# Routing of a mixture of experts: fewer rank products, raw rows of the third tile, tables behind the first gather

## The diff under test

The third tile's rows are transposed raw, as soon as the residual is added and before the second tile's logits, and its logits are scaled by the reciprocal root afterwards; its normalised rows are written by VectorE after the mask. The ranks of all tiles come from three products, signalled apart from the counts, which go to another bank. Ranks keep their offset of one. Exponentials are masked and summed before the ranks are read, and the rest of the tables is made behind the first selection. The transpositions of `p` go from the middle of the loop to behind the router's logits. In a pair, the scatter of the last tile goes behind the transpositions of the hidden rows and of the next gathered rows, and the transposition of the scatter weights behind those of the second expert.

```diff
@@ -681,16 +681,19 @@
                 act.wait_ge(h_ready, 2 * tt + 2)
                 norm(1, tt, acc[:, tt, :], x3[:, tt, :])
 
-            act.wait_ge(xn_ready, 2 * TT)
-            a(acc[64:128, 2, 0:512], acc[0:64, 2, 512:1024], ACT.Copy).then_inc(folded, 1)
-
             def gather_act(n):
                 act.wait_ge(gath_done, n + 1)
                 a(xs, bank[2][:, :], ACT.Copy).then_inc(xs_ready, 1)
 
 
+            for k in range(2):
+                act.wait_ge(pTt_done, k + 1)
+                a(pT[:, k, :], bank[k][:, 0:NT], ACT.Copy).then_inc(pT_ready, 1)
             act.wait_ge(rl_ready, 1)
             a(exw.rearrange("p t e -> p (t e)"), exw.rearrange("p t e -> p (t e)"), ACT.Exp).then_inc(rl_ready, 1)
+            act.wait_ge(xn_ready, 2 * TT)
+            act.wait_ge(xT_done, 6 + 2 * TT)
+            a(acc[64:128, 2, 0:512], acc[0:64, 2, 512:1024], ACT.Copy).then_inc(folded, 1)
             gather_act(0)
 
             act.wait_ge(rl_done, TT)
@@ -721,9 +724,6 @@
 
             with act.Fori(0, MID) as p:
                 pair_act(p)
-            for k in range(2):
-                act.wait_ge(pTt_done, k + 1)
-                a(pT[:, k, :], bank[k][:, 0:NT], ACT.Copy).then_inc(pT_ready, 1)
             for n in range(6):
                 w = TW[n // 2]
                 act.wait_ge(pj_done, n + 1)
@@ -1071,19 +1071,23 @@
                         dve.wait_ge(shifted, 1)
                         V.tensor_tensor(A, A, x3[0:64, 2, 512:1024], ALU.add).then_inc(h_ready, 1)
                     else:
-                        if tt == 2:
-                            dve.wait_ge(shifted, 1)
                         V.tensor_tensor(A, A, bank[4 + (2 * tt + hf) % 4][0:w, :], ALU.add).then_inc(h_ready, 1)
                 if tt == 2:
                     hnT_evac(1, 1, gffn)
-                rms(1, tt, acc)
-            hnT_evac(1, 2, gffn)
+                    hnT_evac(1, 2, gffn)
+                    root(1, 2)
+                else:
+                    rms(1, tt, acc)
 
 
             for tt in range(TT):
                 w = TW[tt]
                 dve.wait_ge(rl_done, max(tt + 1, 2))
-                link(V.tensor_tensor(lg[0:w, tt, :], bank[6 + tt // 2][0:w, 32 * tt:32 * tt + 32], brb[0:w, :], ALU.add))
+                rl = bank[6 + tt // 2][0:w, 32 * tt:32 * tt + 32]
+                if tt < 2:
+                    link(V.tensor_tensor(lg[0:w, tt, :], rl, brb[0:w, :], ALU.add))
+                else:
+                    link(V.scalar_tensor_tensor(lg[0:w, tt, :], rl, rstd[0:w, 2:3], brb[0:w, :], ALU.mult, ALU.add))
                 link(V.max(mtop[:, tt, :], lg[:, tt, :]))
 
             def bce(x_):
@@ -1099,8 +1103,14 @@
             link(V.tensor_tensor(msk, msk, eqm, ALU.mult))
             link(V.tensor_tensor(msk, msk, gtm, ALU.add))
             link(V.memset(msk[64:128, 2, :], 0.0))
+            dve.sem_inc(mask_ready, 1)
             V.tensor_tensor(exw, lg, bce(mtop[:, :, 0:1]), ALU.subtract).then_inc(rl_ready, 1)
-            dve.sem_inc(mask_ready, 1)
+            V.tensor_scalar(x3[:, 2, :], acc[:, 2, :], rstd[:, 2:3], None, ALU.mult).then_inc(xn_ready, 1)
+            link(V.memset(rk[:, :, NE:NE + 2], -1.0))
+            link(V.memset(wt[:, :, NE:NE + 2], 0.0))
+            dve.wait_ge(rl_ready, 2)
+            link(V.tensor_tensor(exw, exw, msk, ALU.mult))
+            link(V.reduce_sum(mcol[:, 4:7].unsqueeze(2), exw, AX.X))
             def p_evac(n):
                 dve.wait_ge(pw_done, n + 1)
                 V.tensor_copy(p_all, bank[4][:, 0:384]).then_inc(pw_ready, 1)
@@ -1130,18 +1140,15 @@
 
 
             dve.wait_ge(rank_done, 1)
-            link(V.memset(rk[:, :, NE:NE + 2], -1.0))
-            link(V.tensor_scalar(rk[:, :, 0:NE], bank[5][:, 0:96].rearrange("p (t e) -> p t e", t=TT), 1.0, None, ALU.add))
-            link(V.tensor_tensor(rk[:, :, 0:NE], rk[:, :, 0:NE], msk, ALU.mult))
-            link(V.tensor_scalar(rk[:, :, 0:NE], rk[:, :, 0:NE], -1.0, None, ALU.add))
+            link(V.scalar_tensor_tensor(rk[:, :, 0:NE], bank[5][:, 0:96].rearrange("p (t e) -> p t e", t=TT), 1.0, msk, ALU.add, ALU.mult))
             select(0)
             hot(0)
 
-            cntb = bank[5][:, 96:128]
+            cntb = bank[7][:, 0:32]
+            dve.wait_ge(rank_done, 2)
             link(V.tensor_scalar(nov, cntb, float(SLOTS), None, ALU.is_gt))
             for r in range(2, 5):
-                link(V.tensor_scalar(ind, cntb, float(SLOTS * r), None, ALU.is_gt))
-                link(V.tensor_tensor(nov, nov, ind, ALU.add))
+                link(V.scalar_tensor_tensor(nov, cntb, float(SLOTS * r), nov, ALU.is_gt, ALU.add))
             link(V.tensor_tensor_scan(cinc, ones[:, 0:NE], nov, 0.0, ALU.mult, ALU.add))
             link(V.tensor_scalar(ind, cinc, c("pidx"), None, ALU.is_le))
             link(V.reduce_sum(opass[:, 0:1], ind, AX.X))
@@ -1153,12 +1160,8 @@
             link(V.tensor_scalar(dtab[:, 0:EXTRA], ident[:, 0:EXTRA], opass[:, 0:1], None, ALU.mult))
             V.tensor_scalar(dtab[:, EXTRA:2 * EXTRA], ident[:, 0:EXTRA], opass[:, 1:2], None, ALU.mult).then_inc(tab_made, 1)
 
-            dve.wait_ge(rl_ready, 2)
-            link(V.tensor_tensor(exw, exw, msk, ALU.mult))
-            link(V.reduce_sum(mcol[:, 4:7].unsqueeze(2), exw, AX.X))
             link(V.tensor_scalar(mcol[:, 4:7], mcol[:, 4:7], 1e-30, None, ALU.max))
             link(V.reciprocal(mcol[:, 4:7], mcol[:, 4:7]))
-            link(V.memset(wt[:, :, NE:NE + 2], 0.0))
             link(V.tensor_tensor(wt[:, :, 0:NE], exw, bce(mcol[:, 4:7].unsqueeze(2)), ALU.mult))
 
             V.tensor_copy(selw[:, :, 0, 0:NE], wt[:, :, 0:NE]).then_inc(selw_ready, 1)
@@ -1265,11 +1268,14 @@
 
             def transposes(r, tt, extra=None):
 
-                if r == 2 and tt < 2:
+                raw = r == 2 and tt < 2 or r == 1 and tt == 2
+                if r == 1 and tt == 2:
+                    pe.wait_ge(h_ready, 6)
+                elif r == 2 and tt < 2:
                     pe.wait_ge(acc_add, extra * 5 + (5 * NR + 2 + min(2 * (tt + 1), 5)))
                 else:
                     pe.wait_ge(xn_ready, TT * r + tt + 1 if r < 2 else 2 * TT + 1)
-                rows_ = acc if r == 2 and tt < 2 else x3
+                rows_ = acc if raw else x3
                 for b in range(2):
                     if tt == 2:
                         pe.wait_ge(hnT_ready, 6 * r + b + 1)
@@ -1550,21 +1556,20 @@
             out_tile(2)
             transposes(1, 1)
             logits(0)
+            transposes(1, 2)
             logits(1)
-            transposes(1, 2)
-
             logits(2)
 
+            pe.wait_ge(ple_full, 32)
+            for k in range(2):
+                for tt in range(TT):
+                    w = TW[tt]
+                    last = tr(bank[k][:, tt * P:tt * P + w], p_tok[0:w, tt, k * P:k * P + P], ident[0:w, 0:w])
+                last.then_inc(pTt_done, 1)
+
             def ple_proj():
-                pe.wait_ge(ple_full, 32)
-                for k in range(2):
-                    for tt in range(TT):
-                        w = TW[tt]
-                        last = tr(bank[k][:, tt * P:tt * P + w], p_tok[0:w, tt, k * P:k * P + P], ident[0:w, 0:w])
-                    last.then_inc(pTt_done, 1)
                 pe.wait_ge(ple_full, 48)
                 pe.wait_ge(acc_add, 2 + 5 * MID)
-                pe.wait_ge(pT_ready, 2)
                 for n in range(6):
                     tt, hf = n // 2, n % 2
                     w = TW[tt]
@@ -1576,12 +1581,12 @@
                 pe.wait_ge(pj_ready, 6)
 
             pe.wait_ge(mask_ready, 1)
-            tri = c("triu")
-            for tt in range(TT):
-                for s in range(tt + 1):
-                    mm_(bank[5][:, 32 * tt:32 * tt + 32], tri if s == tt else ones, msk[:, s, :], start=s == 0, stop=s == tt)
+            m96 = msk.rearrange("p t e -> p (t e)")
+            mm_(bank[5][:, 0:96], c("triu"), m96, start=True, stop=False)
+            mm_(bank[5][:, 32:96], ones, m96[:, 0:64], start=False, stop=False)
+            mm_(bank[5][:, 64:96], ones, m96[:, 0:32], start=False, stop=True).then_inc(rank_done, 1)
             for s in range(TT):
-                last = mm_(bank[5][:, 96:128], ones, msk[:, s, :], start=s == 0, stop=s == TT - 1)
+                last = mm_(bank[7][:, 0:32], ones, m96[:, 32 * s:32 * s + 32], start=s == 0, stop=s == TT - 1)
             last.then_inc(rank_done, 1)
             def gather(chosen, half):
 
@@ -1604,12 +1609,14 @@
                     last = tr(bank[4][:, tt * P:tt * P + P], selw[:, tt].rearrange("p a s -> p (a s)"), ident)
                 last.then_inc(pw_done, 1)
 
+            pe.wait_ge(xn_ready, 2 * TT)
             gather(1, 0)
             gather_T(0)
             pe.wait_ge(tab_made, 1)
             mm_(bank[6][:, 0:2 * EXTRA], ones, dtab, start=True, stop=True).then_inc(ob_done, 1)
             weights_T(0)
             pe.wait_ge(bt_full, 48)
```

(10 more changed lines are left out.)

## The computation

```python
def moe_ffn(x, w_router, b_router, w_gate, b_gate, w_up, b_up, w_down, b_down):   # x = rmsnorm(h, g_ffn)
    logits = (xt @ w_router + b_router).astype(jnp.float32)
    top_val, top_idx = lax.top_k(logits, TOP_K)           # TOP_K = 4 of 32
    top_w = jax.nn.softmax(top_val, axis=-1)
    ...                                                   # sort the assignments by expert, rank in the expert
    def expert_block(args):
        tok, e = args
        xb = xt[tok]
        g = jnp.minimum(xb @ w_gate[e] + b_gate[e], SWIGLU_LIMIT)
        u = jnp.clip(xb @ w_up[e] + b_up[e], -SWIGLU_LIMIT, SWIGLU_LIMIT)
        return (g * jax.nn.sigmoid(SWIGLU_ALPHA * g) * (u + 1.0)) @ w_down[e] + b_down[e]
    ...                                                   # weighted rows are added to their tokens
```

## Where the time went without the edit

| what | value |
|---|---|
| time, median of 3 runs | 1344.92 us (1343.02 to 1347.77) |
| the profiled execution | 1344.88 us, span 1343.1 us |
| PE / DVE / ACT busy | 1285.0 / 418.2 / 245.2 us |
| DMA, mean over the span | 334 GB/s |
| DMA from 400 to 1250 us | 422 GB/s |
| last output product to first gate product | 321.85 to 346.67 us |

### One profiled run, no edit

How to read it: one execution, slowest core, us unless ns; L and a number is a source line. 1 busy time by engine, 2 the same in 40 slices (tenths; PEclk the granted TensorE clock), 3 DMA queues, 4 the chain that set the end, 5 groups by cost and what they waited for, 6 DMA issues and landing times.

```text
span 1343.1 us, 14708 instructions
## 1 busy us (share of the span) xinstructions
PE 1285.0 (96%) x5767; PEld 549.6 (41%) x5767; DVE 418.2 (31%) x680; ACT 245.2 (18%) x437; POOL 35.0 (3%) x52
## 2 busy tenths in 40 slices
PE   6999899998999999999999999999999999999987
PEld 4666567655333333333333333333333333333342
DVE  5589944423412122221212220221212212121224
ACT  4455341102101101111010111101010111100033
POOL 3000210010000000000000000000000000000000
PEclk8999999999999999999999999999999999999998
DMA  9333243194599999999999999999999999999941
GB/s 289 118 96 124 92 139 120 48 358 165 229 391 422 422 422 422 422 422 422 422 422 422 422 422 421 421 422 422 422 422 422 422 422 422 422 422 422 422 177 40
DMA packets 90540, 448.37 MB, mean 334 GB/s; under 512 B 9165, under 2 KB 36401, under 8 KB 40849
## 3 DMA queue, kind: packets, MB, share of 16 engines
q1 hardware_dynamic: 89696, 446.85, 82.6%
q0 software_dynamic: 816, 1.15, 0.4%
HBM read 444.13 MB, written 3.84 MB: 334 GB/s over the span
## 4 chain that ended last, share of the span: by engine, by line
PE 76%; DMA 12%; DVE 8%; ACT 2%; issue 1%; SPq 1%; DVEq 0%; ACTq 0%
PE bank L1621 41%; DMA ring<-in_w_up 11%; PE bank L1301 7%; PE bank L1591 5%; PE bank L1632 5%; PE bank L1531 3%; PE bank L1415 2%; PE bank L1704 2%; PE bank L1644 2%; PE bank L1635 1%; PE bank L1651 1%; ACT hnT L707 1%; PE bank L1574 1%; SPq L387 1%; PE bank L1279 1%
## 5 line engine op out<-in xcount | busy, mean ns | idle before, releaser
L1621 PE MATMUL bank<-ring,hnT 128*64 128x512 f32 x3072 | 677.5, 595 | 16.6 <-ACT hnT L707 8.9
L1621 PEld LDWEIGHTS bank<-ring,hnT 128*64 128x64 f32 x3072 | 215.6, 137 | 454.2 <-issue 427.6
L1301 PE MATMUL bank<-hnT,ring 128*128 128x320 f32 x576 | 169.2, 445 | 1.2 <-DVE hnT L795 1.2
L1178 DVE TENSOR_SCALAR zT<-bank 128x512 f32<-128x512 f32 x32 | 22.1, 692 | 470.0 <-PE bank L1621 470.0
L1301 PEld LDWEIGHTS bank<-hnT,ring 128*128 128x128 f32 x576 | 107.6, 193 | 46.6 <-issue 6.5
L1591 PE MATMUL bank<-xkv,zT 128*64 128x512 f32 x396 | 92.3, 601 | 1.6 <-DVE zT L1109 1.6
L1180 DVE TENSOR_SCALAR zT<-bank 128x512 f32<-128x512 f32 x32 | 22.1, 692 | 209.5 <-PE bank L1621 209.5
L712 ACT ACTIVATE att<-bank 64x512 f32<-64x512 f32 x64 | 37.9, 592 | 233.0 <-PE bank L1621 232.2
L1192 DVE TENSOR_TENSOR zT<-zT,bank 128x512 f32<-128x512 f32 x85 | 58.4, 687 | 48.6 <-PE bank L1632 43.0
L689 ACT ACTIVATE hnT<-bank 128x512 f32<-128x512 f32 x33 | 19.7, 598 | 280.3 <-PE bank L1591 280.3
L1632 PE MATMUL bank<-att,zT 128*128 128x512 f32 x136 | 66.1, 618 | 1.3 <-ACT att L712 1.3
(11 more groups left out here) (376 smaller groups left out, 829.0 us busy)
## 6 DMA issues: line engine op xcount, KB each, us to landing
ring<-in_w_gate SPq DMA_DIRECT2D x128, 1024.0 KB, 19.6
ring<-in_w_up SPq DMA_DIRECT2D x128, 1024.0 KB, 22.5
ring<-in_w_down SPq DMA_DIRECT2D x128, 1024.0 KB, 19.0
ring<-in_w_in SPq DMA_DIRECT2D x18, 1024.0 KB, 5.5
ring<-in_w_out SPq DMA_DIRECT2D x4, 1024.0 KB, 9.3
ring<-in_w_ple_gate SPq DMA_DIRECT2D x4, 1024.0 KB, 22.5
ring<-in_w_ssm_up SPq DMA_DIRECT2D x2, 1024.0 KB, 4.8
ring<-in_state_ml_c SPq DMA_DIRECT2D x4, 512.0 KB, 6.1
```

What stands on the lines that cost most here:

```text
L1301: last = mm_(bank[z_bank(n)][:, 0:NT], wz[:, k, half * P:half * P + P], hn3[:, k, :], start=k == 0, stop=k == KD - 1)
L1621: last = mm_(dst[64 * hf:64 * hf + 64, :], srcT[:, (k % 4) * P + 64 * (k // 4):(k % 4) * P + 64 * (k // 4) + 64], w3(s, 2, D)[:, k % 2, 51 ...
```

## Measured

The edit saved 0.54% of the run time.

The kernel takes 1338.45 us after the change (median of 6 runs, 1336.93 to 1340.12) and 1344.53 us before it in the same comparison (6 runs); the ratio is 0.9946, with a 95% interval of 0.9924 to 0.9968. The profiled execution of after took 1336.93 us, with a span of 1335.1 us.

The account below looks back on a forecast made before the run. Transfers were taken to bound the expert loop, while routing ahead delays the whole stream. Routing's net 3.9 us, the gather clock's 1.2 and the loop's 0.5 made 5.6 us saved: 1339.3 us, range 1336.5 to 1342.5.

Parts of the forecast that it names:

- The transfers bound the loop: Expert loop: transfers set the pace, with DMA share 1.01 and PE busy 197.26 of 200 us between 500 and 700 us.
- The covered wait is mostly exchanged for another: Expert loop: PE's 8.9 us wait for the hidden copy mostly becomes waiting for weights; 0.5 us gained, first and last expert.
- Ranks before counts: Routing: ranks alone in three products, six instructions, about 1.45 us, with counts running beside VectorE; 2.6 us saved.
- One rank operation instead of three, less the work that VectorE does before: Routing: three 0.27 us rank operations become one, saving 0.6 us; row scaling and masked exponentials cost some 0.3 us.
- The third tile's raw transposition: Routing: the third tile's transposition, 1.03 us, and its evacuation pass beside the second tile's logits; about 1.0 us saved.
- The clock of the gather: Gather after ranks and counts: PE almost without a pause, so 2.4 GHz is expected sooner; 1.2 us saved.
- The strongest way to a slower kernel: Gather through first projections: fewer rank products leave 1.2 GHz, costing about 5 us; kernel at 1346 us; slower 0.05.

## Review

### Why the prediction was right, and which term was mis-sized

The prediction was 1339.3 us, 5.6 us faster, in a range of 1336.5 to 1342.5; the kernel takes 1338.45 us, 6.1 us faster. The main cause of the outcome is that the routing, from the last output product to the first gate product, takes 4.5 us less (24.82 and 20.35 us) and the stream of expert weights, which sets the pace from there on, starts that much earlier. With the routing changed alone the kernel took 1339.59 us, with the loop changed alone 1344.27 us, against 1344.77 us before. With the mask held back by 5 us in the changed kernel it took 1343.85 us.

- **The transfers bound the loop.** Right. The prediction read it from a DMA share of 1.01 at 422 GB/s between 500 and 700 us. From the first load for the second expert to the last transfer that PE waited for, seven traces show 891.3 to 892.0 us, whatever the order of work in the pairs. 10.4 us of additional PE work in the loop moved the end of the stream by 0.2 us. The Trainium skill, "DMA: Bandwidth & Descriptors", section "Bandwidth", has 425 GB/s measured for a transfer of 16 MB; the 422 GB/s of this trace, with loads of 1 MB issued one behind the other, lie close to it.
- **The covered wait is mostly exchanged for another.** Right. PE's waits for the copy of the hidden rows went from 8.9 us to none, its waits for weights from 7.7 to 16.4 us; the wait in the middle of the loop, 1.0 us, is gone. Half a microsecond was counted for the first and last expert; the traces show 0.7 us in the last pair (44.2 and 43.4 us from the last transfer waited for to the end of the last projection) and no reliable difference in the stream. The loop changed alone gained 0.5 us, which its interval doesn't tell from nothing.
- **Ranks before counts.** Right: 2.6 us were expected. Ahead of the ranks' use stood 4.06 us of rank and count products, and after the change 1.49 us. With six small rank products in place of the three put back into the changed kernel, and signalled with the three counts, the routing took 2.4 us longer.
- **One rank operation instead of three, less the work that VectorE does before.** Right in size: 0.3 us net expected, and from the products to the gather it is 1.62 us before and 1.28 after. But VectorE did not set it. Its masked exponentials end 0.2 us after the rank products (332.77 and 332.58 us) and it has the selection at 333.66 us; the gather starts at 333.86, when TensorE is through with the counts, which the prediction took to be hidden.
- **The third tile's raw transposition.** Right: about 1.0 us expected; from the last output product to the first rank product it is 11.40 us before and 10.22 after, 1.2 us.
- **The clock of the gather.** This is the term that was mis-sized. It was put at 1.2 us, on the ground that PE goes almost without a pause from ranks to counts to gather and would reach the 2.4 GHz level sooner. The gather went from 4.46 to 4.07 us only, 0.4 us. The premise held, since PE is busy from 331.09 us on, but the granted clock is still 0.50, the 1.2 GHz level, until 336 us, averages 0.70 to 336.8 us and is 1.00 only after that; six of the gather's twelve instructions start before 336.0 us. In all seven traces the gather takes between 4.0 and 4.7 us, against 2.58 us in the loop. Even the 0.4 us are not safe: with the routing changed alone the gather took 4.72 us, more than the 4.46 before.

So the terms of the routing come to 4.5 us where 5.1 were predicted. The measured gain is nevertheless the larger one. In the profiled pair of executions the rest is 1.0 us ahead of the routing, in code that the change leaves alone, 0.6 us in the stream, 0.7 us in the last pair, and 1.2 us behind it, most of it (1.05 us) in the sixteen transpositions after the last scatter, 3.23 us before at a lower clock and 2.18 after. The kernel with the loop changed alone has 2.18 us there too, and the changed kernel with the mask held back 2.66, so that part varies between executions; none of it is put down to the change. Why the medians differ by 6.1 us and not by 5.2, the 4.5 of the routing and the 0.7 of the last pair, is not settled; it is within the interval (4.3 to 10.2 us, from the ratio and 1344.53 us). One possible part, not shown, is the clock in the old routing: in the trace of the kernel with the loop changed alone it averaged 0.50 from 327 to 339 us, where the kernel before kept 1.00 until 329.8, and that routing took 26.52 us instead of 24.82. That the measured 6.1 us come so close to the forecast 5.6 is therefore in part luck: the clock term fell 0.8 us short, and time that the sum did not have made up for it.

The strongest way to a slower kernel, a clock that stays at 1.2 GHz through gather, biases and first projections for want of rank products, did not come: the clock stays there through ranks, counts and the first half of the gather, but from the end of the gather to the first gate product it is 3.28 us before and 3.29 after.

### What to carry to other kernels

Where a stream of transfers is at its rate from some point on, work ahead of that point counts in full and work beside the stream counts almost nothing: look for the first load that waits for a buffer, and shorten what stands before it. A wait that disappears in such a loop must be looked up in the list of waits again, since it may stand there under another name. Look at the clock behind a pause: in the trace of the change TensorE has no product for 2.3 us, and the work after it runs at 0.50 from 331.0 to 336.0 us. Taking out a part of that work hardly shortened the rest: the gather behind it took 4.07 us in place of 4.46, and 4.12 with the products put back.

### What the runs showed of the hardware that was not expected

Before the last transpositions, where TensorE jumps over the passes for overflowing experts that this input doesn't need, PE stands for 2.4 to 2.5 us in five traces, the kernel before and the changed one among them, and the list of its waits names nothing that it waits for. In two traces the pause is absent, that of the changed kernel with nine small rank and count products in place of six, and that of the changed kernel with three times the transpositions of the scatter weights. From the last transfer waited for to the end they take 97.6 and 98.2 us, the others 100.0 to 102.0, and so the kernel with more work in its loop is the fastest of all, at 1335.62 us.

The DMA records show what goes with the pause. The profile has a queue for instructions, q8, that moves blocks of 16 KB; for which engine, it does not say. In each of the five traces such a block starts 0.1 us before the last scatter ends (1284.61 and 1284.71 us in the changed kernel), and the transpositions start 2.5 to 2.6 us after it (1287.13). In the two traces without the pause the block came 5.1 and 5.7 us before the end of the last scatter (1284.63 and 1289.71 us, 1279.81 and 1285.55 us). By the Trainium skill, "Runtime: NRT & Kernel Launch", section "Instruction fetch mechanics", a jump to code that is not in the window already fetched has to wait for that code. The traces agree: the pause comes at a jump, together with a fetched block, and is absent where the block was there earlier. The number of TensorE instructions ahead of the jump does not decide by itself, since the kernel before and the one with the loop changed alone also form ranks and counts from nine small products, and pause. Where the code of the jump's target lies was not varied, so the cause is not fully shown. For small edits it means that 2.4 us can go with a few instructions more, as in these two runs, whatever the edit does otherwise.
